# A gated short convolution: a third buffer for the centre tap, and a new place for it in ScalarE's program

### What does this kernel compute?

```python
def mixer_c(x, w_in, b_in, conv_w, conv_b, w_out, b_out):
    h = x @ w_in + b_in                                   # (B, L, 3*D_C)
    bg, cg, v = jnp.split(h, 3, axis=-1)
    y = bg * dwconv(cg * v, conv_w, conv_b)               # width 3, per channel
    return y @ w_out + b_out

for i in range(2):
    m = mixer_ab(h, ...) if i == 0 else mixer_c(h, ...)
    h = layer_norm(ALPHA * h + m, ...)
    f = conv_glu(h, ...)                                  # (silu(dwconv(g)) * v) @ w_down
    h = layer_norm(ALPHA * h + f, ...)
```

### What does the change do?

ScalarE makes the centre tap of a chunk directly after it has moved out that chunk's values, instead of after the gates of the chunk two before. A third tap buffer, `gb2` seen as float32, takes the place of the wait on the gates of chunk j-2; the wait is now on chunk j-3. VectorE's program keeps its order and uses the new buffers. Before layer 1's feed-forward ScalarE waits once for the last gate product, since `gb2` is written there.

```diff
+    cms = [cb2[:, 0, :], cb2[:, 1, :], gb2[:, :, :].rearrange("p s w -> p (s w)").bitcast(F32)]
...
             if h == 1:
                 act.wait_ge(*at("gpad", l))
+            elif l == 1:
+                act.wait_ge(*at("y", 1, 7, 2))
...
             def centre(j):
-                if j >= 2:
-                    act.wait_ge(*at("y", h, j - 2, 2))
-                act.activation(out=cb2[:, j % 2, 0:nh], in_=cvb[:, j, 1:nh + 1], func=AF.Identity,
+                if j >= 3:
+                    act.wait_ge(*at("y", h, j - 3, 2))
+                act.activation(out=cms[j % 3][:, 0:nh], in_=cvb[:, j, 1:nh + 1], func=AF.Identity,
                                bias=pcol("conv_c_b", j), scale=pcol("conv_c_w", 8 + j)) \
                     .wait_op(*at("cv", h, j, 2), "sem-ge").then_inc(*done("cv_mid", h, j))
 
             for kind, j in M1_STEPS:
                 if kind == "p":
                     products(j)
-                    if j < 2:
-                        centre(j)
+                    centre(j)
                 else:
                     for x in range(3):
                         bg.unit()
-                    if j + 2 < 8:
-                        centre(j + 2)
...
             def taps(j):
-                cb, cv = cb2[:, j % 2, :], cvb[:, j, :]
+                cb, cv = cms[j % 3], cvb[:, j, :]
...
-                                             scalar=pcol("b_in_c", j), in1=cb2[:, j % 2, a - lo:b - lo], op0=ALU.add, op1=ALU.mult) \
+                                             scalar=pcol("b_in_c", j), in1=cms[j % 3][:, a - lo:b - lo], op0=ALU.add, op1=ALU.mult) \
```

### What did one profiled run look like?

One profiled execution on the slowest core, in us unless ns is written; L12 is line 12 of the kernel. 1 busy time (PEld: TensorE's weight loads), 2 busy tenths in 40 slices (PEclk: granted clock), 3 DMA queues, 4 the chain that ended last, 5 costly groups with the idle time before them and its releaser, 6 DMA issues.

```text
span 1459.5 us, 25465 instructions; the slowest of 8 cores (1455.1 to 1459.5 us)
## 1 busy us (share of the span) xinstructions
PE 1381.3 (95%) x9666; PEld 933.0 (64%) x9666; DVE 954.8 (65%) x1599; ACT 783.3 (54%) x1386; POOL 183.1 (13%) x316
## 2 busy tenths in 40 slices
PE   4999789999999999999999999999999999999995
PEld 2667456666666666666666666666666666666675
DVE  4555777897722677842488578768685237978665
ACT  1445776877800787730265246258775028676245
POOL 2000431111101111110000101011111001121100
PEclk9999999999999999999999999999999999999998
DMA  9464434744455454455524533544445555685535
GB/s 140 55 115 117 111 96 71 119 73 73 74 66 76 61 80 73 74 83 73 77 42 75 87 59 54 92 65 81 73 73 79 80 74 79 97 132 111 77 42 78
DMA packets 75429, 118.89 MB, mean 81 GB/s; under 512 B 5520, under 2 KB 38080, under 8 KB 75312
## 3 DMA queue, kind: packets, MB, share of 16 engines
q0 software_dynamic: 60720, 100.88, 45.6%
q1 hardware_dynamic: 14592, 16.38, 5.5%
HBM read 200.21 MB, written 8.39 MB: 143 GB/s over the span
## 4 chain that ended last, share of the span: by engine, by line
PE 72%; DVE 14%; ACT 6%; issue 4%; DMA 2%; POOL 1%; DVEq 0%; ACTq 0%; POOLq 0%
PE ps L431 49%; PE ps L649 16%; DVE hr L1103 3%; PE ps L689 2%; DVE hr L1106 2%; DMA hb<-xT 2%; PE ps L555 2%; PE ps L495 1%; DVE arena L1328 1%; DVE cb L1339 1%; DVE cb L1401 1%; ACT cb L974 1%; DVE arena L1394 1%; DVE arena L1411 1%; ACT gb L913 1%
## 5 line engine op out<-in xcount | busy, mean ns | idle before, releaser
L431 PE MATMUL ps<-hb,ringA 128*128 128x344 bf16 (+9 forms) x5952 | 876.8, 310 | 41.6 <-DMA hb<-xT 21.8
L431 PEld LDWEIGHTS ps<-hb,ringA 128*128 128x128 bf16 x5952 | 583.3, 98 | 330.1 <-issue 47.4
L782 ACT ACTIVATE hb<-hr,PT 128x344 bf16<-128x344 f32 (+6 forms) x144 | 96.0, 671 | 280.6 <-DVE hr L1106 280.6
L649 PE MATMUL ps<-arena,ringB 128*128 128x344 bf16 (+5 forms) x1584 | 231.5, 307 | 1.4 <-DVE hr L1352 0.9
L913 ACT ACTIVATE gb<-ps,PT 128x344 bf16<-128x344 f32 (+5 forms) x264 | 144.2, 546 | 164.9 <-PE ps L431 156.1
L649 PEld LDWEIGHTS ps<-arena,ringB 128*128 128x128 bf16 x1584 | 153.0, 97 | 78.8 <-issue 3.0
L1459 POOL DMA_DIRECT2D ringA<-wA x130 | 93.0, 715 | 748.9 <-PE ps L431 588.2
L1352 DVE SCALAR_TENSOR_TENSOR hr<-hr,DT,ps 128x344 f32<-128x344 f32 (+5 forms) x72 | 40.4, 568 | 152.1 <-PE ps L649 152.1
L1328 DVE SCALAR_TENSOR_TENSOR arena<-ps,PT,cb 128x330 bf16<-128x330 f32 (+3 forms) x180 | 94.9, 568 | 47.8 <-PE ps L431 37.6
L1339 DVE SCALAR_TENSOR_TENSOR cb<-gb,PT,cb 128x1017 f32<-128x1017 bf16 (+3 forms) x60 | 77.1, 1284 | 73.4 <-ACT cb L916 73.4
L916 ACT ACTIVATE cb<-ps,DT,PT 128x330 f32<-128x330 f32 (+3 forms) x180 | 114.0, 633 | 0.0
(11 more groups left out here) (142 smaller groups left out, 1265.0 us busy)
## 6 DMA issues: line engine op xcount, KB each, us to landing
ringA<-wA POOLq DMA_DIRECT2D x130, 512.0 KB, 6.8
ringB<-wB POOLq DMA_DIRECT2D x27, 704.0 KB, 8.8
hb<-xT POOLq DMA_DIRECT2D x6, 688.0 KB, 33.8
hr<-xT SPq DMA_DIRECT2D x2, 2064.0 KB, 9.1
hr<-xT POOLq DMA_DIRECT2D x3, 1376.0 KB, 14.8
outT<-hr SPq DMA_DIRECT2D x2, 1376.0 KB, 7.4
hb<-wB POOLq DMA_DIRECT2D x10, 256.0 KB, 9.2
hr<-hr SPq DMA_DIRECT2D x64, 32.2 KB, 3.5
```

What stands on the lines that cost most here:

```text
L431: mm = pe.matmul(ps[b][:, 0:n], lhs(k), rhs(k), start=(k == 0), stop=(k == nk - 1))
L649: mm = pe.matmul(ps[where[e]][:, 0:b - a], ringB[:, (B0[s, h] + oc) % RB, k, :], hid[:, k, a - lo:b - lo], start=(k == 0), stop=(k == NFC ...
L782: act.activation(out=hb[:, c, it.a:it.b], in_=it.src(c), func=AF.Identity, bias=pcol(bname, off + c), scale=pcol(gname, off + c)) \
```

### What were the times without the change?

| | |
|---|---|
| time, median of 3 runs | 1460.62 us (lowest 1460.36) |
| span of the profiled execution, slowest core | 1459.5 us (cores: 1455.1 to 1459.5) |
| TensorE busy | 1381.3 us (95%) |
| VectorE busy | 954.8 us (65%) |
| ScalarE busy | 783.3 us (54%) |
| GpSimd busy | 183.1 us (13%) |
| granted TensorE clock, mean of each core | 0.989 to 0.992 |

### What did the forecast say?

TensorE was taken to bound the kernel. Gains of 0.5 + 1.4 + 0.5 + 1.1 + 1.3 = 4.8 us, less 0.5 us for later layer-norm steps, gave 1460.6 - 4.3 = 1456.3 us, range 1453.8 to 1459.6 us.

### Faster or slower?

Run time stayed within half a per cent, down by 0.48%.

| | before | after |
|---|---|---|
| time, median | 1460.86 us | 1453.54 us |
| span of the profiled execution (slowest core) | 1459.5 us | 1454.8 us |
| spans of its cores | 1455.1 to 1459.5 us | 1446.2 to 1454.8 us |
| TensorE busy | 1381.3 us | 1382.7 us |
| VectorE busy | 954.8 us | 954.3 us |

The ratio is 0.9952, with a 95% interval of 0.9936 to 0.9968: the kernel is 7.0 us faster (4.7 to 9.3). The busy times of the engines moved by 1.4 us at most, so no engine does noticeably less work; TensorE waits less. The median of 1460.86 us before counts a fourth run, which at 1708.53 us fell into a slower state of the chip and is left out of the ratio (without it the median is 1460.62 us). The prediction was 1456.3 us, and the measured median lies 0.3 us under its range.

A forecast was written before the change was run, and what follows sets the result against it.

The forecast's parts named there:

- The main cause: Layer-1 mixer: VectorE, idle 11.7 us for centre taps at 16 chunks, makes TensorE wait; speeding VectorE gains at most 7.4 us.
- The first two terms: First mixer pass: TensorE's stall near 752 us shrinks by 0.48 us, the one near 776 us by 0.94 + 0.48 us.
- the third: Second mixer pass: TensorE's stall near 874 us shrinks by 0.5 us, as in the first pass.
- the last two: Second pass's stall near 899 us (1.1 us) and the waits before the two output projections (1.3 us) go wholly.
- the 1.1 us: Second mixer pass: TensorE's stall near 899 us, taken as 4.00 - 2.92 us, goes wholly.
- an estimated 0.5 us: Deducted from the gain: ScalarE blocks on VectorE's last product before its layer-norm steps of the pass, which come later.
- the time could end slower, near 1463 us: ScalarE's moments, roots and squares behind the centre tap stall VectorE's layer-norm steps by more than the 0.5 to 0.9 us saved per cycle.
- the centre tap was late only because it reuses the buffer of chunk j-2: Mixer: the tap waits for chunk j-2's gates only through buffer reuse; a third buffer gets it done during VectorE's gates.
- the 0.94 us that I had named: Middle of a mixer pass: VectorE's idle for the centre tap was given as 0.48 to 0.94 us each.

### Why was the prediction right in its sum and short of the time?

**The main cause was named rightly.** The kernel is faster because VectorE no longer waits for ScalarE's centre tap between the gates of one chunk and the products of the next, and TensorE, which bounds the kernel, waited for those products. VectorE's wait for centre taps fell from 11.7 to 1.4 us, TensorE's waits for VectorE from 7.4 to 2.6 us, and the stretch from the first product to the last update behind the output projection from 238.5 to 233.4 us on every core. With VectorE's freed time filled by two operations of 0.9 us together ahead of the taps, all else as in the changed kernel, that stretch went back to 238.6 us and the time to 0.9995 of the kernel before.

**The terms of the sum.** For the five stalls of TensorE (two in each pass, and those ahead of the two output projections) I had put gains of 0.5, 1.4, 0.5, 1.1 and 1.3 us, in sum 4.8 us. The stalls shrank by 0.57, 1.26, 0.60, 1.07 and 1.27 us, in sum 4.77 us. The first two terms were read from VectorE's idle time ahead of the taps that feed a stall, the third was taken over from the first pass, and the last two were whole stalls. There is some luck in the 1.1 us: I read that stall from a window that ended at 900 us, while it lasted until 900.15 and was 1.23 us long, and 0.16 us of it stayed, so that it did not go wholly. Of the 10.3 us of idle that VectorE lost (11.7 - 1.4) less than half came back as time: only what lay ahead of a stall of TensorE counted.

**The step that failed.** I took off an estimated 0.5 us, because ScalarE would do its layer-norm steps later, behind the centre tap; no measurement stood behind that size. The delay is real: the moments came behind the tap, and VectorE waited 5.8 us for them in four places. It cost nothing, as these waits fall into the gates, where VectorE waited for TensorE anyway (2.9 us of idle around one such place before the change, 0.68 + 0.65 + 0.59 us for TensorE and 0.94 us for the tap; 1.59 + 0.41 us after). With the centre tap made one layer-norm step later, that wait fell to 3.3 us, and the stretch from the first product to the last update stayed at 233.4 us. The same numbers answer the way in which I said the time could end slower, near 1463 us, by the same delay: it did not come about.

**What the explanation lacked.** I said that the centre tap was late only because it reuses the buffer of chunk j-2. That was less than half of it. The buffer did hold six of the twelve taps of chunks 2 to 7, for 3.9 us of ScalarE's time in all, but also these stood behind ScalarE's layer-norm steps. With the third buffer alone, and the centre tap in its old place in ScalarE's program, the stretch was 236.4 us: 2.1 of the 5.1 us. VectorE's idles in the middle of a pass also reached 1.36 us (chunks 5 and 7) and not only the 0.94 us that I had named, and with the buffer alone these two were still 1.08 and 0.90 us. In the other six taps ScalarE stood in front of a layer-norm output operation that waited for VectorE (1.33 us for L1106 at one of them), and the ready centre tap stood behind it. The Trainium skill says on its page "Perfetto Trace Analysis", section "Tensor Engine Instruction (MATMUL, LD_WEIGHTS)", that the queues of ScalarE and VectorE are strictly first in, first out. By that rule a tap whose own data and buffer are free must still wait for what is ahead of it, and the trace agrees: three idles of 0.48 us a pass stayed as they were with the buffer alone and went with the new place. The same page's section "Optimization Strategy" says that a gap which keeps repeating on the engine that should be saturated can mean too few buffers. For TensorE's repeated stalls here that holds for 2.1 of the 5.1 us, by measurement.

**The time itself.** It came out 2.8 us under the prediction (1453.54 against 1456.3 us). Of this about 0.5 us is the deduction that was not due, 0.3 us lies between the sum of the stalls and the 5.1 us of the stretch, and about 1.9 us lies outside the mixer (7.0 - 5.1). For that last part the prediction had no term. Running the changed kernel again gave 6.7 us, so about 1.6 us outside. Both intervals (4.7 to 9.3 and 4.4 to 8.9 us) still allow 5.1 us, and the filled kernel shows no difference beyond its own interval. The landing of the last stores varies from 3.5 to 9.2 us between cores and executions and is long enough to hide or feign such an amount, but that the change shortens it was not shown. Another candidate is TensorE's clock in layer 1's feed-forward: behind an idle time of 2.5 us the granted clock fell to 0.50 for about 3.4 us on seven of eight cores before, on two after, on one when the changed kernel ran again, and on all eight with VectorE's freed time filled. The stretch from the mixer's last update to VectorE's last layer-norm operation took 487.6 us on the slowest profiled core before and 486.0 us on the slowest after, which is of the size that is missing. But the clock differs between cores of one execution of one kernel, and no run shows that the change is what moves it. This part stays open.

### What carries over to other kernels?

An operation that is late can be held twice, by its buffer and by what stands ahead of it on its engine; look at the instruction just before it on the timeline, and at what that one waited for, before taking a wait on a reused buffer for the whole cause. Count only the idle time that precedes a stall of the engine that bounds the kernel: here 4.8 of 11.7 us. Work that is pushed back costs nothing where its reader has to wait for the bounding engine in any case, so look for that slack before charging for it.

### What did the runs show of the hardware?

A stretch inside the kernel repeats far better than the whole: its length was 233.3 to 233.5 us on all 16 cores of the two profiled executions of the changed kernel, while the cores' spans went from 1445.8 to 1454.8 us. So a difference of 0.3 us can be read from such a stretch, while the intervals of the ratios here reach about 2 us to either side. One operation on 300 elements shows as 0.52 us, but two in a row held VectorE for only 0.9 us, so an operation's cost to its engine is read from start to start. One fall of TensorE's granted clock to 0.50 for about 3.4 us, behind an idle time of 2.5 us, went with a stretch around it that was about 1.5 us longer (487.5 to 488.1 us on cores with it, 485.8 to 486.7 us without), and it came on some cores and not on others that ran the same program.
